# Prompt attention with keys on partitions and a separate pass for the maxima

## The edit

Scores are formed with keys on partitions, for four heads at once (512 columns), so that the exponentials come out as the next product needs them. A step is one block of 128 keys of one branch; ScalarE takes the exponentials straight from PSUM. The maximum of each query row comes from a pass of its own (high parts alone, queries on partitions), one pair ahead, spread between the steps. The selection mask and the negated maxima are 18 more contraction rows beside the 64 features; the causal and window edges are a further product with the identity. A column of ones beside the values gives the row sums. The warming matmuls are gone. The low parts of group 1's queries and the mask rows lie in the space of the weight ring, whose early loads end three tiles sooner (EARLY 21 for 24).

```diff
-WARM_START, WARM_GROUP = 6, 2
 CONV_STEPS = 3
-EARLY = 24
+EARLY = 21
...
+    QLM = [place("QLM0", [P, R, TP], F32R, r_y), place("QLM1", [P, R, NP_TOK], F32R, r_w)]
+    KE = [[place(f"KE{b}{g}", [P, NP_TOK], F32R, r_xl + (2 * b + g) * size(NP_TOK)) for g in range(G)] for b in range(2)]
     KL = [place("KL0", [P, TP], F32R, r_y + size(R, TP) + size(2, TP)), place("KL1", [P, TP], F32R, r_f)]
...
+        def maxima(m):
+            return [("cmp", m)] + [(WINDOW, m, r) for r in range(R)] + [("turn", m)] + \
+                [(SELECTED, m, r) for r in range(R)] + [("rows", m)]
+
+        between = [[] for _ in steps]
+        for m in range(N_PH):
+            todo = [("out", m // G - 1)] if m and m % G == 0 else []
+            todo += [("cmpv", m)] + (maxima(m + 1) if m + 1 < N_PH else [])
+            n = last_step[m, SELECTED] - first_step[m, WINDOW]
+            for j, item in enumerate(todo):
+                between[first_step[m, WINDOW] + n * j // len(todo)].append(item)
+        between[-1].append(("out", QT_N - 1))
+        flow = maxima(0) + [item for items in between for item in items]
+        unit_of = {item: u for u, item in enumerate(flow)}
+        by_act = [item[0] in ("turn", "rows") for item in flow]
+
+
...
+        HALF = [slice(0, HD), slice(HD, P)]
+        AT_ROWS = [HD, 0]
+        STACK = [slice(0, HD + MR), slice(0, P)]
+
+        HIGHS = [(QT[:, r, 0:NP_TOK], QH[:, r, 0:NP_TOK]) for r in range(R)] + \
+            [(kv(name)[HALF[g], 0:NP_TOK], KE[b][g][HALF[g], :]) for b, name in enumerate(("ks", "kw")) for g in range(G)] + \
+            [(KCT[:, 0:NB], KCH[:, :]), (ATC[:, AC_CAUS:AC_CAUS + P], CAUSR[:, :]), (ATC[:, AC_WM:AC_WM + P], FARR[:, :]),
+             (ident, IDR[:, :])]
+        LOWS = [(QT[HALF[g], r, 0:NP_TOK], QH[HALF[g], r, 0:NP_TOK], QLM[g][HALF[g], r, 0:NP_TOK], r + 1)
+                for r in range(R) for g in (1, 0)] + \
+            [(kv(name)[HALF[g], 0:NP_TOK], KE[b][g][HALF[g], :], KL[b][HALF[g], 0:NP_TOK], R + 2 * b + g + 1)
+             for b, name in enumerate(("ks", "kw")) for g in range(G)] + \
+            [(KCT[:, 0:NB], KCH[:, :], KCL[:, :], R + 5)]
         N_STORES = []
...
-            sp.wait_ge(p_pv, len(units))
+            sp.wait_ge(p_v, N_STEPS)
             for k in range(KT):
                 sp.dma_start(Y[:, k, :], xT[k]).then_inc(x_again, 16)
             weights(EARLY, N_W - EARLY)
...
+            split(0, EARLY // RING)
+            pool.wait_ge(full["in"], N_IN)
+            pool.wait_ge(w_split, EARLY + RING)
+            pool.memset(QLM[1][HALF[0], :, :].bitcast(F32), 0.0).then_inc(q_zero, 1)
+            split(EARLY // RING, N_W // RING)
...
+            def unit(item):
+
+                kind, m = item[0], item[1]
+                i, g = (m // G, m % G) if kind != "out" else (m, 0)
+                u, b = unit_of[item], unit_banks(item)
+                tile_q = slice(i * P, (i + 1) * P)
+                if u >= 2:
+                    pe.wait_ge(a_act if by_act[u - 2] else a_dve, taken(flow[u - 2]))
+                if kind == "cmp":
+                    for r in range(R):
+                        qh, ql = QH[HALF[g], r, tile_q], QLM[g][HALF[g], r, tile_q]
+                        out = PS[:, b, r * NB:(r + 1) * NB]
+                        pe.matmul(out, qh, KCH[HALF[g], :], start=True, stop=False)
+                        pe.matmul(out, ql, KCH[HALF[g], :], start=False, stop=False)
+                        mm = pe.matmul(out, qh, KCL[HALF[g], :], start=False, stop=True)
+                elif kind == "turn":
+                    pe.wait_ge(p_cpc, m + 1)
+                    mm = pe.transpose(PS[:, b, 0:P], ST[:, 0:P], ident)
+                elif kind == "cmpv":
+                    pe.wait_ge(a_act, taken(("turn", m)))
+                    mm = pe.matmul(PS[:, b, 0:R * HD], PTC[:, :], VBD[:, g, :], start=True, stop=True)
+                elif kind == "rows":
+                    pe.wait_ge(a_dve, taken((SELECTED, m, R - 1)))
+                    for r in range(R):
+                        mm = pe.transpose(PS[0:MR, b, r * P:(r + 1) * P], MX[:, r, :], ident)
+                elif kind == "out":
+                    pe.wait_ge(p_mixed, G * i + G)
+                    for r in range(R):
+                        mm = pe.transpose(PS[:, b, r * P:(r + 1) * P], OC[:, r, :, :].rearrange("p g d -> p (g d)"), ident)
+                else:
+                    keys = key_blocks(i, kind)
+                    for h in range(-(-len(keys) // 4)):
+                        w = min(4, len(keys) - 4 * h) * P
+                        at = (keys[0] + 4 * h) * P
+                        mm = pe.matmul(PS[:, b + h, 0:w], QH[HALF[g], item[2], tile_q], KE[kind][g][HALF[g], at:at + w],
+                                       start=True, stop=True)
+                mm.then_inc(a_full, 1)
 
             def scores(n):
...
             def scores(n):
-                i, g, kind, r, k0, nk = units[n]
...
-            def turn_probs(n):
-                i, g, kind, r, k0, nk = units[n]
-                if n >= 1:
-                    pe.wait_ge(p_c0, n)
-                if kind == "cmp":
-                    keep_warm(WARM_GROUP if n else WARM_START, 4 if n else 6)
...
-                    mm.then_inc(p_t1, 1)
+                    pe.wait_ge(p_exp, n - 1)
+                if n == first_step[m, WINDOW]:
+                    pe.wait_ge(a_act, taken(("rows", m)))
+                out = PS[:, 4 + n % 2, :].rearrange("p (r q) -> p r q", r=R)
+                keys, tile_q = slice(kb * P, (kb + 1) * P), slice(i * P, (i + 1) * P)
+                qh = QH[HALF[g], :, tile_q]
+                pe.matmul(out, KL[kind][HALF[g], keys], qh, start=True, stop=False)
+                pe.matmul(out, KE[kind][g][HALF[g], keys], qh, start=False, stop=False)
+                edge = CAUSR if kb == i else FARR if kind == WINDOW and kb == i - 4 else None
+                if edge is not None:
+                    pe.matmul(out, edge[:, :], IDR[:, None, :].to_broadcast([P, R, P]), start=False, stop=False)
+                pe.matmul(out, KE[kind][g][STACK[g], keys], QLM[g][STACK[g], :, tile_q], start=False, stop=True).then_inc(p_b, 1)
 
             def values(n):
-                i, g, kind, r, k0, nk = units[n]
...
             def values(n):
...
+                m, kind, kb = steps[n]
+                g = m % G
+                pe.wait_ge(p_exp, n + 1)
+                begin, end = n == first_step[m, kind], n == last_step[m, kind]
+                if begin and m:
+                    pe.wait_ge(p_mixw if kind == WINDOW else p_mixed, m)
                 for r in range(R):
+                    mm = pe.matmul(PS[:, 6 if kind == WINDOW else 7, r * (HD + 1):(r + 1) * (HD + 1)],
+                                   PT[:, n % 4, r * P:(r + 1) * P], VNAT[:, kind, kb, g, :],
+                                   start=(begin and r == 0), stop=(end and r == R - 1))
+                mm.then_inc(p_v, 1)
+
+            pe.wait_ge(q_lo, len(LOWS) + 2 * G)
+            pe.wait_ge(q_hi, len(HIGHS))
+            pe.wait_ge(q_zero, 1)
+            pe.wait_ge(v_ones, 1)
+            pe.wait_ge(ln_ve, NCH)
+            for item in maxima(0):
+                unit(item)
             scores(0)
...
+                act.wait_ge(p_b, n + 1)
+                if n >= 4:
+                    act.wait_ge(p_v, n - 3)
+                act.activation(PT[:, n % 4, :], PS[:, 4 + n % 2, :], ACT.Exp, scale=SCALE).then_inc(p_exp, 1)
+
+            def empty(item):
+
+                kind, m = item[0], item[1]
+                b = unit_banks(item)
+                if kind == "cmp":
+                    act.wait_ge(p_cin, m + 1)
+                    act.activation(ST[:, 0:P], ST[:, 0:P], ACT.Exp, scale=SCALE).then_inc(p_cexp, 1)
+                elif kind == "turn":
+                    act.wait_ge(a_full, unit_of[item] + 1)
+                    act.activation(PTC[:, :], PS[:, b, 0:P], ACT.Copy).then_inc(a_act, 1)
+                elif kind == "rows":
+                    i, g = m // G, m % G
+                    act.wait_ge(a_full, unit_of[item] + 1)
+                    act.activation(QLM[g][AT_ROWS[g]:AT_ROWS[g] + MR, :, i * P:(i + 1) * P],
+                                   PS[0:MR, b, :].rearrange("p (r q) -> p r q", r=R), ACT.Copy).then_inc(a_act, 1)
+                elif kind == "out":
+                    act.wait_ge(a_full, unit_of[item] + 1)
+                    act.activation(XH[:, 0:4, m * P:(m + 1) * P], PS[:, b, :].rearrange("p (r q) -> p r q", r=R),
+                                   ACT.Copy).then_inc(p_ohi, 1)
+
+            for item in maxima(0):
+                empty(item)
...
-                for n, (src, hi, lo) in enumerate(SPLITS):
-                    dve.wait_ge(q_hi, n + 1)
+                for b in range(2):
+                    for g in range(G):
+                        dve.tensor_tensor(KE[b][g][HALF[1 - g], :].rearrange("p (k t) -> p k t", t=64),
```

(155 more changed lines are left out.)

215 lines of the change are left out of this document (52 added, 163 removed).

## The computation

```python
def _masked_softmax(s, mask, axes):
    s = jnp.where(mask, s.astype(jnp.float32), NEG_INF)
    m = jnp.max(s, axis=axes, keepdims=True)
    e = jnp.where(mask, jnp.exp(s - m), 0.0)
    return e / jnp.maximum(jnp.sum(e, axis=axes, keepdims=True), TINY)
...
# for each block of 128 queries
p_c = _masked_softmax(q . k_cmp * scale, m_c)         # 32 compressed keys
o_c = p_c . v_cmp
imp = sum of p_c over the 4 heads and over pairs of compressed keys
score = imp + FORCE_BONUS for block 0, the own and the one before; -FORCE_BONUS for later ones
idx = top 8 of the 16 blocks of 64 keys
o_s = _masked_softmax(q . k[idx] * scale, kpos <= t) . v[idx]
o_w = _masked_softmax(q . k_win * scale, last 512 keys) . v_win
return gt[..., 0:1] * o_c + gt[..., 1:2] * o_s + gt[..., 2:3] * o_w
```

## Where the time went without the edit

| | |
|---|---|
| time, median of 3 | 3200.72 us (3196.14 to 3223.54) |
| profiled execution | 3169.33 us, span 3167.6 us, granted clock 0.924 |
| busy, whole span | PE 2967.1 (94%), DVE 1272.6 (40%), ACT 517.7 (16%), POOL 662.3 (21%) |
| values of the prompt, L802 | 1056 records, from 537.5 to 1014.6 us |
| weight high part on POOL, L485 | 1128 ns each |
| weight low part on POOL, L487 | 2620 ns each |
| reload of the residual input | 8 x 546 KB, 7.0 us to land |

### Its profile

The page is one execution under the profiler, slowest core; times in us unless marked ns, Lnnn a source line. Parts: engine busy times, 40 slices in busy tenths (PEclk is TensorE's granted clock), DMA queues, the critical chain, the costliest instruction groups (busy, mean ns, idle before and its releaser), DMA issues.

```text
span 3167.6 us, 41955 instructions
## 1 busy us (share of the span) xinstructions
PE 2967.1 (94%) x16857; PEld 2757.8 (87%) x16857; DVE 1272.6 (40%) x2170; ACT 517.7 (16%) x891; POOL 662.3 (21%) x358
## 2 busy tenths in 40 slices
PE   8978788999998989999999999889899999999996
PEld 8978655677887979999999998789799999999994
DVE  4998024445765052222222223861332222222224
ACT  3011113222334040000000000420130000000002
POOL 3421000000000203332332321222122223332220
PEclk9987867566999999999999999989999999999998
DMA  4114540000001101111111110111111111111101
GB/s 149 60 33 149 131 158 2 1 1 1 1 1 64 41 14 41 53 45 41 46 40 46 40 46 27 40 41 34 34 34 47 40 40 40 53 46 40 46 13 57
DMA packets 82868, 145.21 MB, mean 46 GB/s; under 512 B 26383, under 2 KB 54287, under 8 KB 82447
## 3 DMA queue, kind: packets, MB, share of 16 engines
q1 hardware_dynamic: 60126, 129.68, 13.3%
q10 hardware_dynamic: 22640, 14.16, 1.5%
HBM read 134.88 MB, written 13.07 MB: 47 GB/s over the span
## 4 chain that ended last, share of the span: by engine, by line
PE 84%; DVE 9%; ACT 3%; issue 2%; DMA 1%; SPq 1%; DVEq 0%; ACTq 0%
PE PS L519 46%; PE PS L500 6%; PE PS L505 6%; PE PS L504 6%; PE PS L802 5%; PE PS L743 2%; DVE CA L1273 2%; PE PS L617 2%; PE PS L778 1%; PE PS L744 1%; PE PS L745 1%; PE PS L570 1%; DVE Y L1434 1%; PE PS L579 1%; PE PS L608 1%
## 5 line engine op out<-in xcount | busy, mean ns | idle before, releaser
L519 PE MATMUL PS<-XH,WH 128*128 128x364 f32 x3048 | 682.8, 333 | 58.2 <-ACTq L967 16.3
L485 POOL CAST WH<-RAW 128x1024 fp32r<-128x1024 f32 x177 | 199.7, 1128 | 2387.6 <-PE PS L519 1885.7
L519 PE MATMUL PS<-XH,WL 128*128 128x364 f32 x3048 | 678.8, 331 | 0.0
L519 PE MATMUL PS<-XL,WH 128*128 128x364 f32 x3048 | 678.8, 331 | 0.0
L519 PEld LDWEIGHTS PS<-XH,WH 128*128 128x128 f32 x3048 | 537.1, 190 | 60.6 <-issue 41.6
L519 PEld LDWEIGHTS PS<-XL,WH 128*128 128x128 f32 x3048 | 535.8, 190 | 0.0
L519 PEld LDWEIGHTS PS<-XH,WL 128*128 128x128 f32 x3048 | 535.8, 190 | 0.0
L487 POOL TENSOR_TENSOR WL<-RAW,WH 128x1024 fp32r<-128x1024 f32 x177 | 463.8, 2620 | 14.2
L1609 DVE TENSOR_TENSOR HT<-SL,PS 128x1092 f32<-128x1092 f32 x44 | 56.9, 1292 | 867.7 <-PE PS L519 851.1
L500 PE MATMUL PS<-HH,WH 128*128 128x364 f32 x1056 | 351.0, 332 | 15.1 <-DVE HL L1615 8.1
L505 PE MATMUL PS<-HL,WH 128*128 128x364 f32 x1056 | 348.1, 330 | 0.0
(11 more groups left out here) (239 smaller groups left out, 2712.3 us busy)
## 6 DMA issues: line engine op xcount, KB each, us to landing
RAW<-wst SPq DMA_DIRECT2D x174, 512.0 KB, 3.4
KVP<-cache SPq DMA_DIRECT2D x64, 128.0 KB, 2.2
XRAW<-xT SPq DMA_DIRECT2D x8, 546.0 KB, 10.4
Y<-xT SPq DMA_DIRECT2D x8, 546.0 KB, 7.0
yT<-Y ACTq DMA_DIRECT2D x3, 1456.0 KB, 9.6
PG<-cache SPq DMA_DIRECT2D x64, 64.0 KB, 2.3
PG<-cache ACTq DMA_DIRECT2D x64, 64.0 KB, 2.4
win_old<-win_past SPq DMA_DIRECT2D x1, 4032.0 KB, 16.7
```

Source lines behind the costliest of these rows:

```text
L485: pool.tensor_copy(WH[:, s, :], RAW[:, s, :]).then_inc(hi_done, 1)
L519: mm = pe.matmul(PS[:, 3 * bank_set + c, 0:CH], w, x[:, k, c * CH:(c + 1) * CH], start=(q == 0 and w is hi and x is XH), stop=(q == len(ks ...
```

## Timing with the edit

Slower: a run takes 5.9% more time than it did.

The changed kernel takes 3369.83 us (median of 10 runs, 3363.13 to 3381.52) against 3189.1 us for the kernel before in the same comparison: a ratio of 1.0587, 95% interval 1.0552 to 1.0622. It is slower. Its profiled execution has a span of 3363.6 us at a granted clock of 0.862, where the kernel before had 3167.6 us at 0.924.

A forecast was written before the change was run, and what follows sets the result against it. Prompt attention was taken as bound by TensorE, 98% busy. TensorE work -10, VectorE passes before the first score +10, late projection weights +10, early tiles -25 summed to -15 us: 3185 us, range 3125 to 3255.

The forecast's parts named there:

- The warming matmuls: Prompt attention: dropping 16 groups, 2.93 us each at low clock and half that at full, saves TensorE about 35 us.
- counter-case: Attention without warming: clock stays low to the fifth tile and bubbles open, giving 3250 us; slower by over 1% got 0.24.
- The clock might rise early: First query tiles: denser columns may raise the clock before 760 us; 3130 us in reach; faster by over 1% got 0.36.
- The sum of TensorE's work: Prompt attention: TensorE's own work, priced at full clock, falls by some 10 us.
- the dropped transposes: Attention: 528 transposes of the probabilities at 0.11 us each go, saving 58 us.
- the new maxima pass: Attention: one added score pass for the maxima, 528 blocks at 0.105 us, costs 55 us.
- edge products and transposes of the maxima: Attention: 40 new edge passes of 512 columns cost 17 us, and 64 transposes of the maxima 7 us.
- The early tiles: First query tiles: fewer handovers and denser columns, with VectorE's serial chain limiting the first three, gain 25 us.
- The two side terms: Outside TensorE's own work: VectorE passes before the first score and late projection weights after attention, +10 us each.

## Afterwards

### Why the prediction was wrong

The forecast was 3185 us, about the same as before, and the result is 3370 us. The main cause is TensorE's clock. The attention of the kernel before ran at 1.00 from 798 us on, and the changed kernel's stays at 0.50 (1.2 GHz) throughout, but for two rises of some 3 us. What it lost are the warming matmuls and the transposes on 128 rows of the array. Most of its score products contract over 64 rows only, as the old ones did (some 209,000 columns in either kernel). The same kernel with the score products and the maxima pass on all 128 rows, the added ones zero, takes 3083 us at a clock of 1.00 from 750 us on.

**Where the 196 us are.** The attention grew from 496 to 692 us. The old kernel with its warming matmuls taken out, which leaves its clock at 0.50 as well, needs 662 us for it. So 165 us are, net of the warming's own time, the clock that the old kernel had in its later tiles, and 30 us are what the new form costs more at the same low clock.

**The warming matmuls.** The prediction booked them as 35 us of work saved and priced all other work at full clock; that the clock might suffer without them was left to a counter-case outside the sum. This is the step that failed. Taken out of the old kernel alone they cost 165 us (the attention went from 496 to 662 us). They were the lift that the clock needed: in the old trace each rise at 696, 767 and 798 us comes just behind such a group.

**Warming alone does not mend it.** With the groups back in the changed kernel it took 3336 us. The clock rose behind 12 of the 16 groups, nine times for 3 to 7 us and three times for 20 to 24 us; in the old kernel it stayed up for 218 us from 798 us on. With the maxima pass alone on full rows it took 3333 us, with both 3208 us. As long as its products stay on 64 rows the new form needs a lift and a mix that holds it, and it lost both.

**The clock might rise early.** The prediction expected denser columns (four heads in one pass) to lift the clock. Columns were not what decided. The changed kernel has more columns for each product than the old one and a lower clock; the same columns on 128 rows have the high one. The mechanism of the counter-case, "the clock stays low", was the one that came true, but it was given an end at the fifth tile and 3250 us. Nothing ends it before the attention ends: 3370 us.

The Trainium skill, "TensorE: Matmul & The Clock Gate", section "What's actually happening", says that the gate has two states, 1.2 and 2.4 GHz, that it is set by how busy the array has been recently and that activity releases it. The trace agrees on the two levels. It shows besides that a record's busy time is not a measure of that activity: 50.00 of 50.00 us busy at 0.50, stretch after stretch.

**The sum of TensorE's work.** The prediction had the dropped transposes (58 us) and the new maxima pass (55 us) cancel, and put edge products and transposes of the maxima at 24 us, all at full clock. With the warming its terms add up to 14 us saved, where it wrote some 10. One of them was mis-sized. A pass of 512 columns was taken as 0.42 us from one piece of the chain of waits, and the timeline has 0.23 us from start to start at full clock (0.33 us for the first of a step). The scores share this error in old and new form, but the maxima pass is new: 30 us by this pace for the 55 us booked. An estimate for the low clock, from the pace of the old kernel without warming (0.43 us a pass of 512 columns, 0.21 us a transpose), has the dropped transposes at 112 us and all that is added at 87 us. By columns the new form should thus have needed some 25 us less. It needed 30 us more.

Two things that the sum left out stand against that. The new form changes between 64 rows and more within every step, 447 times against 285 in the old kernel. A pass of 512 columns takes 0.55 us just ahead of a change and 0.59 us just behind one, for 0.43 us, so a change costs some 0.3 us; the 162 more of them make 47 us by this estimate. With the maxima pass alone on full rows, which leaves 295 changes and the clock at 0.50, the attention is 659 us for 692. And TensorE waits more in the early tiles, by 8 us, as the next point says. By these estimates the two together fill the 55 us between the account and the measurement.

**The early tiles.** The prediction expected 25 us from fewer handovers. Between 550 and 700 us TensorE was idle for 13.4 us in the changed kernel and for 5.6 us in the old one without warming, both at a clock of 0.50; so the waits grew. With the clock given back, the new form is what was hoped for as a whole: attention in 402 us against 496, and 3.3% less than the kernel before for the total (ratio 0.9667, 0.9577 to 0.9757).

**The two side terms.** Ten microseconds were booked ahead of the attention, for the extra selector and low parts on VectorE. That was right in kind and in size: 16 passes of 1.22 us stand in the chain from 506.5 us, and TensorE was idle for 10.3 us in front of the first score product (for 12 us in most of the variants that were run), where the kernel before had no wait. It does not show in the difference of the two spans only because the profiled execution of the changed kernel had come to this point 10 us earlier. Ten microseconds more were booked behind the attention, for weights loaded late. That term is zero. The projection starts 9.4 us after the last value product in the old kernel and 9.6 us in the new one, and from there on the two differ by 0.4 us: two of the eight projection tiles still lie split in the ring during the attention, and at 12 us a tile (72 products, 288 in 48.04 us in the chain) they leave time for the next loads.

### What to carry to other kernels

Before taking extra or "useless" TensorE work out, look at the granted clock around it in the old trace: if each rise follows such work, its price is not its own time. A product that contracts over 64 rows costs the same columns as one over 128, but here a kernel that mixed the two was kept at the low clock, and each change between 64 rows and more cost some 0.3 us at that clock. Padding the contraction with zero rows, where space allows, was worth 287 us; where it does not, products with the same number of rows can be kept together, which was not tried here. When a stretch runs at 0.50 with TensorE 100% busy, ask first what would lift the clock there, and only then count passes.

### What the runs showed of the hardware that was not expected

- The same columns got another clock with zeros in 64 more rows: 0.50 on 64 rows, 1.00 from 750 us on with 128 rows (3370 and 3083 us). The run with real data in those rows took 3083 us as well. Whether the clock follows the rows in use or the changes of their number is open: the edits moved both (447 changes and 31). It is not the changes alone, since filler on 128 rows raised the clock from 0.58 to 0.76 with 447 changes in both runs, nor the columns on 64 rows alone, since the old kernel with its warming had as many as the changed kernel with warming, and 0.85 for 0.58 (from 700 to 900 us).
- It goes by degrees. Two of the four passes of a step moved to full rows gave a clock between 0.53 and 0.90 (stretches of 50 us) and 3210 us. One of the four gave 0.50 and 3333 us, but with warming groups beside it 3208 us.
- A change of the number of rows from one product to the next loses time at equal clock. At 0.50, values and three passes of a step took 1.89 + 0.60 + 0.55 + 0.73 us with 64 rows between 128 and 82, and 1.56 + 0.58 + 0.42 + 0.43 us with no product on 64. Passes on 64 rows behind passes on 64 rows took 0.42 to 0.43 us in the old kernel at the same clock. The Trainium skill, "TensorE: Matmul & The Clock Gate", section "Step-by-step: what each phase is for", says that a weight load's time goes by columns and not by rows. The traces agree (0.28 to 0.33 us for 128 columns on 64, 82 and 128 rows at 0.50), and show that a load's place does depend on the rows of the product before it: a load for 82 rows started 0.42 us ahead of its product behind 128 rows and not ahead of it behind 64.
- What stays open is why 528 transposes as filler, with the warming, give only 0.70 to 0.82 (from 700 us on) where the old kernel had 1.00 with as many. The new form's 447 changes of the number of rows against the old kernel's 285 are a candidate that no run tried by itself.
